# A decoder block: the right half of the output projection token tile by token tile, with the router, the top four and the masks per tile beside it

### What does this kernel compute?

```python
D_MODEL, SEQ, N_EXPERTS, EXPERT_TOP_K = 1024, 512, 32, 4
def reference(x, ...):
    h = rmsnorm(x, norm_mix[l])
    ...
    mixed = (jax.nn.sigmoid(ga) * (y_attn @ w_attn_up[l])
             + jax.nn.sigmoid(gp) * (y_pool @ w_pool_up[l]))
    x = x + mixed @ w_out[l]
    h2 = rmsnorm(x, norm_ffn[l])
    x = x + expert_ffn(h2, w_router[l], b_router[l], w_gate_up[l], b_gate_up[l], w_down[l], b_down[l])
    return rmsnorm(x, norm_final)

def expert_ffn(h, w_router, b_router, w_gate_up, b_gate_up, w_down, b_down):
    logits = xt.astype(f32) @ w_router.astype(f32) + b_router.astype(f32)
    top_val, top_idx = lax.top_k(logits, EXPERT_TOP_K)
    gate = jax.nn.softmax(top_val, axis=-1)
    # tokens sorted by expert; for each block of rows of one expert:
    gu = xb.astype(f32) @ w_gate_up[e].astype(f32) + b_gate_up[e].astype(f32)
    g, u = gu[:, 0::2], gu[:, 1::2]
    g = jnp.minimum(g, SWIGLU_LIMIT)
    u = jnp.clip(u, -SWIGLU_LIMIT, SWIGLU_LIMIT)
    act = (u + 1.0) * (g * jax.nn.sigmoid(SWIGLU_ALPHA * g))
    return act @ w_down[e].astype(f32) + b_down[e].astype(f32)
    # times the gate, summed per token
```

### What was edited?

The right half of the projection runs tile after tile through all chunks. When a tile is done, its right half is added, turned (into one bank for four chunks) and routed while TensorE works on the next tile. In the router the token tile is the stationary side and the 32 columns of the router move, so logits come out with tokens on partitions and are not turned back. Top four and masks are made per tile. The pick of the first rows is in bfloat16, with a token's number as place in the tile and tile offset in two columns that are added afterwards. VectorE puts the gather's list ahead of the destinations, the gates and the low part of the first bias. The kept tiles (`h2T_right`, `h2N`, `hot`, `mask` and others) move into ring slots 4 to 7, so the loads of chunks 4 to 7 of expert 0 wait for the stage: chunk 4 for the router, 5 and 6 for the stored rows, 7 for the gates.

```diff
--- before.py
+++ after.py
-                    start_sel = place(a4, "start_sel", [P, 2, NT, CAP])
...
+                    start_sel = place(a4, "start_sel", [P, 2, NT, CAP], BF16)
+                    start_tok = place(a4, "start_tok", [P, 2, NT, 2], BF16)
...
+        hot = raw[:, 7, 0:NT * TOPE * E].rearrange("p (j e) -> p j e", e=E)
+        lg = raw[:, 7, 512:640].rearrange("p (t e) -> p t e", t=NT)
+        v8 = raw[:, 7, 640:672].rearrange("p (t n) -> p t n", t=NT)
@@ -464,21 +475,30 @@
 
             sp.wait_ge(piece_done, N_PROJ + N_UP)
             sp.wait_ge(mix_sum, N_UP)
-            for k in range(DOWN):
+            for k in range(4):
                 load_up(0, k, 0, k)
             sp.wait_ge(lo_done, N_PIECES)
             for k in range(4):
                 load_up(1, k, 1, k - 4)
+            for t in range(NT - 1):
+                sp.wait_ge(h2_ready, t + 1)
+                sp.dma_start(h2_t[t], h2N[:, t, :]).then_inc(h2_stored, 16)
             sp.wait_ge(out_mm, 2)
             for q in range(4):
                 c0 = (q // 2) * (F2 // 2)
                 sp.dma_start(bias_u_raw[E * q:E * q + E, :], b_gate_up[0][:, c0:c0 + F2 // 2]).then_inc(bias_in, 16)
             for q in range(3):
                 sp.dma_start(bias_d_raw[E * q:E * q + E, :], b_down[0]).then_inc(bias_d_in, 16)
-
-            for t in range(NT):
-                sp.wait_ge(h2_ready, t + 1)
-                sp.dma_start(h2_t[t], h2N[:, t, :]).then_inc(h2_stored, 16)
+            sp.wait_ge(h2_ready, NT)
+            sp.dma_start(h2_t[NT - 1], h2N[:, NT - 1, :]).then_inc(h2_stored, 16)
+            sp.wait_ge(router_mm, NT)
+            load_up(0, 4, 0, 4)
+            sp.wait_ge(h2_stored, 16 * NT)
+            load_up(0, 5, 0, 5)
+            load_up(0, 6, 0, 6)
+            sp.wait_ge(g_ready, 1)
+            sp.wait_ge(payload_ready, 1)
+            load_up(0, 7, 0, 7)
             for k in range(4, DOWN):
                 load_up(1, k, 1, k - 4)
             for k in range(4):
...
-            pool.wait_ge(route, 3 * NT + 7)
             pool.wait_ge(start_ready, 1)
             first_gather(0)
             choose_up(0, 0)
...
+                s.activation(h2T_right[:, :, t * P:(t + 1) * P], ps[:, right_bank(t), :].rearrange("p (c n) -> p c n", c=4),
+                             ACT.Copy).then_inc(right_kept, 1)
             act.wait_ge(bias_one, 1)
             s.activation(bias_u[:], bias_u_raw, ACT.Copy).then_inc(bias_hi, 1)
-            act.wait_ge(route, 3 * NT + 2)
+            act.wait_ge(out_mm, 2)
+            act.wait_ge(route, 1)
             for t in range(NT):
                 s.activation(ex[:, t, :], v8[:, t, 0:TOPE], ACT.Exp, bias=nv0[:, t:t + 1],
                              accum_out=exs[:, t:t + 1]).then_inc(exp_gate, 1)
@@ -899,6 +915,7 @@
                     xe_high(u + 1, DOWN - 4)
 
             ehi(0, 0)
+            act.wait_ge(g_ready, 1)
...
-            for t in range(NT):
+            dve.wait_ge(x2_left, 1)
+
+            def x2_rest(t):
+                dve.wait_ge(out_right, t + 1)
                 v_.tensor_tensor(X[:, t, T:D], X[:, t, T:D], ps[:, t, :], ALU.add).then_inc(x2_right, 1)
-            turned_out(5)
-            turned_out(7)
-            dve.wait_ge(x2_left, 1)
-            dve.wait_ge(x2_right, NT)
-            for t in range(NT):
+
+            def h2_rows(t):
+                dve.wait_ge(x2_right, t + 1)
                 dve.wait_ge(rstd_ready, NT + t + 1)
                 v_.scalar_tensor_tensor(h2N[:, t, :], X[:, t, :], rstd[:, 1, t:t + 1], g_ffn[:], ALU.mult, ALU.mult)\
                   .then_inc(h2_ready, 1)
...
+            def choose_four(t):
+
+                dve.wait_ge(router_mm, t + 1)
+                v_.scalar_tensor_tensor(lg[:, t, :], ps[:, 4, t * E:(t + 1) * E], rstd[:, 1, t:t + 1], br[:],
+                                        ALU.mult, ALU.add).then_inc(logits_kept, 1)
+                dve.wait_ge(logits_kept, t + 1)
+                v_.max(v8[:, t, :], lg[:, t, :]).then_inc(topk_step2, 1)
+                dve.wait_ge(topk_step2, 4 * t + 1)
+                v_.max_index(i8[:, t, :], v8[:, t, :], lg[:, t, :]).then_inc(topk_step2, 1)
+                dve.wait_ge(topk_step2, 4 * t + 2)
+                v_.tensor_copy(i4[:, TOPE * t:TOPE * t + TOPE], i8[:, t, 0:TOPE]).then_inc(topk_step2, 1)
+                dve.wait_ge(topk_step2, 4 * t + 3)
+                v_.tensor_tensor(hot[:, TOPE * t:TOPE * t + TOPE, :], e_row[:].unsqueeze(1).to_broadcast([P, TOPE, E]),
+                                 i4[:, TOPE * t:TOPE * t + TOPE].unsqueeze(2).to_broadcast([P, TOPE, E]), ALU.is_equal)\
+                  .then_inc(topk_step2, 1)
+                dve.wait_ge(topk_step2, 4 * t + 4)
+                v_.tensor_reduce(mask[:, t, :], hot[:, TOPE * t:TOPE * t + TOPE, :].rearrange("p k e -> p e k"), AX_X,
+                                 ALU.max).then_inc(mask_ready, 1)
+
+            x2_rest(0)
+            x2_rest(1)
+            h2_rows(0)
+            x2_rest(2)
+            h2_rows(1)
+            choose_four(0)
+            h2_rows(2)
+            choose_four(1)
+            x2_rest(3)
+            choose_four(2)
+            h2_rows(3)
+            choose_four(3)
             v_.tensor_scalar(nv0[:], v8[:, :, 0], -1.0, None, ALU.mult).then_inc(route, 1)
...
+            dve.wait_ge(mask_ready, NT)
+            v_.tensor_tensor(start_tok[:], tok2[:].unsqueeze(1).to_broadcast([P, 2, NT, 2]),
+                             mask[:, :, 0:2].rearrange("p t e -> p e t").unsqueeze(3).to_broadcast([P, 2, NT, 2]), ALU.mult)\
+              .then_inc(start_step, 1)
             dve.wait_ge(pos_mm, 1)
...
-            dve.wait_ge(route, 3 * NT + 6)
+            dve.wait_ge(start_mm, 1)
+            v_.tensor_copy(start_two[:], ps[0:CAP, 5, 0:4].rearrange("p (e two) -> p e two", two=2)).then_inc(start_step, 1)
+            dve.wait_ge(start_step, 4)
+            v_.tensor_tensor(start_tab[:], start_two[:, :, 0], start_two[:, :, 1], ALU.add).then_inc(start_ready, 1)
+            dve.wait_ge(route, 2)
             v_.tensor_tensor(prod[:].rearrange("p (t k) e -> p t k e", t=NT),
-                             hot[:].rearrange("p (t k) e -> p t k e", t=NT),
+                             hot.rearrange("p (t k) e -> p t k e", t=NT),
                              dpos[:].unsqueeze(2).to_broadcast([P, NT, TOPE, E]), ALU.mult).then_inc(route, 1)
+            dve.wait_ge(route, 3)
+            v_.tensor_reduce(dest_f[:], prod[:], AX_X, ALU.add).then_inc(route, 1)
+            dve.wait_ge(route, 4)
+            v_.tensor_copy(dest[:], dest_f[:]).then_inc(route, 1)
+            dve.wait_ge(exp_gate, NT)
+            v_.reciprocal(exr[:], exs[:]).then_inc(route, 1)
+            dve.wait_ge(route, 6)
+            dve.wait_ge(payload_set, 1)
+            v_.tensor_tensor(payload[:, :, 2].bitcast(F32).rearrange("p (t k) -> p t k", t=NT), ex[:],
+                             exr[:].unsqueeze(2).to_broadcast([P, NT, TOPE]), ALU.mult).then_inc(payload_ready, 1)
+
             def bias_low(q):
                 r = slice(E * q, E * q + E)
                 dve.wait_ge(bias_hi, 1)
                 v_.tensor_tensor(bias_u[r, :], bias_u_raw[r, :], bias_u[r, :].bitcast(F32), ALU.subtract)\
                   .then_inc(bias_lo, 1)
 
-            bias_low(1)
-            dve.wait_ge(start_mm, 1)
-            v_.tensor_copy(start_tab[:], ps[0:CAP, 5, 0:2]).then_inc(start_ready, 1)
-            dve.wait_ge(route, 3 * NT + 7)
-            v_.tensor_reduce(dest_f[:], prod[:], AX_X, ALU.add).then_inc(route, 1)
-            dve.wait_ge(route, 3 * NT + 8)
-            v_.tensor_copy(dest[:], dest_f[:]).then_inc(payload_ready, 1)
-
             def elo(u, off):
 
                 dve.wait_ge(ehi_done, u * STEP + (off + 1))
@@ -1236,14 +1267,15 @@
 
             elo(0, 0)
 
...
+            bias_low(1)
             bias_low(3)
...
             v_.tensor_reduce(found[:, 0:2], pick2[:], AX_X, ALU.add).then_inc(extra_fill, 1)
+            dve.wait_ge(g_turned, 1)
             xe_low(0)
             dve.wait_ge(extra_mm, 1)
...
-            for n in range(2):
+            def turn_x2(bank, col, c, t):
+
+                return nc.tensor.transpose(ps[:, bank, col * P:(col + 1) * P], X[:, t, c * P:(c + 1) * P], ident[:])
+
+            def turn_right(t):
+
+                pe.wait_ge(x2_right, t + 1)
+                if t < 3:
+                    pe.wait_ge(h2T_act if t == 1 else h2T_dve, 1 + (t + 1) // 2 if t != 1 else 2)
+                else:
+                    pe.wait_ge(right_kept, 1)
+                for c in range(KC // 2, KC):
+                    last = turn_x2(right_bank(t), c - KC // 2, c, t)
+                last.then_inc(right_turned, 1)
+
+            def route_left(t):
+
+                for c in range(KC // 2):
+                    last = m_(ps[:, 4, t * E:(t + 1) * E], h2T(c)[:, t * P:(t + 1) * P], wr[:, c, :],
```

(175 more changed lines are left out.)

### Where does the old version spend its time?

How to read it: one execution, slowest core, us unless ns; L and a number is a source line. 1 busy time by engine, 2 the same in 40 slices (tenths; PEclk the granted TensorE clock), 3 DMA queues, 4 the chain that set the end, 5 groups by cost and what they waited for, 6 DMA issues and landing times.

```text
span 1565.5 us, 19499 instructions
## 1 busy us (share of the span) xinstructions
PE 1476.7 (94%) x6820; PEld 1056.6 (67%) x6820; DVE 1209.5 (77%) x875; ACT 1024.4 (65%) x791; POOL 354.0 (23%) x296
## 2 busy tenths in 40 slices
PE   6998889995999999999999999999999999999983
PEld 5876667873666666766676666766676666676662
DVE  4478773617887888888888888888888888888881
ACT  4243564313676777777777777777777777777771
POOL 2150000005613222222222322222222222232212
PEclk9999799997999999999999999999999999999996
DMA  7311112263799999999999999999999999999943
GB/s 246 108 56 64 54 55 108 107 269 125 280 390 366 372 371 381 381 380 381 377 372 379 381 376 378 377 377 386 375 376 369 380 382 375 385 380 378 380 136 123
DMA packets 101455, 467.11 MB, mean 298 GB/s; under 512 B 14241, under 2 KB 14753, under 8 KB 68657
## 3 DMA queue, kind: packets, MB, share of 16 engines
q1 hardware_dynamic: 91088, 439.01, 73.0%
q0 software_dynamic: 10336, 27.70, 7.3%
HBM read 447.08 MB, written 19.60 MB: 298 GB/s over the span
## 4 chain that ended last, share of the span: by engine, by line
PE 85%; DVE 6%; DMA 3%; ACT 3%; issue 2%; POOL 1%; SPq 0%; POOLq 0%; ACTq 0%; PEldq 0%; DVEq 0%
PE ps L1342 26%; PE ps L1344 26%; PE ps L1343 26%; PE ps L1564 1%; PE ps L1581 1%; PE ps L1572 1%; DVE score L1043 1%; DVE top L1041 1%; DMA late_dram<-xy,y_tab 1%; DVE score L1025 1%; DMA late_dram<-X 1%; PE ps L1426 1%; ACT whi L744 1%; DMA xy<-h_dram,gather_tab 1%; DVE wlo L968 1%
## 5 line engine op out<-in xcount | busy, mean ns | idle before, releaser
L1214 DVE TENSOR_TENSOR lo<-raw,hi 128x2048 fp32r<-128x2048 f32 x384 | 874.3, 2290 | 175.6 <-ACT hi L859 175.5
L859 ACT ACTIVATE hi<-raw 128x2048 fp32r<-128x2048 f32 x384 | 735.7, 1916 | 204.1 <-PE ps L1344 203.1
L1342 PE MATMUL ps<-hi,xeh 128*96 128x512 f32 x1024 | 408.3, 399 | 0.0
L1344 PE MATMUL ps<-hi,xel 128*96 128x512 f32 x1024 | 403.2, 394 | 0.0
L1343 PE MATMUL ps<-lo,xeh 128*96 128x512 f32 x1024 | 403.0, 394 | 0.0
L1342 PEld LDWEIGHTS ps<-hi,xeh 128*96 128x96 f32 x1024 | 165.8, 162 | 79.8 <-DVE lo L1214 11.4
L1344 PEld LDWEIGHTS ps<-hi,xel 128*96 128x96 f32 x1024 | 165.9, 162 | 72.1
L1343 PEld LDWEIGHTS ps<-lo,xeh 128*96 128x96 f32 x1024 | 166.1, 162 | 67.1
L1342 PE MATMUL ps<-hi,aTh 128*96 128x512 f32 x512 | 204.9, 400 | 5.5 <-DVE aTl L1233 5.5
L1344 PE MATMUL ps<-hi,aTl 128*96 128x512 f32 x512 | 202.7, 396 | 0.0
L1343 PE MATMUL ps<-lo,aTh 128*96 128x512 f32 x512 | 202.4, 395 | 0.0
(11 more groups left out here) (220 smaller groups left out, 1346.5 us busy)
## 6 DMA issues: line engine op xcount, KB each, us to landing
raw<-in_w_gate_up_dram SPq DMA_DIRECT2D x256, 1024.0 KB, 7.8
raw<-in_w_down_dram SPq DMA_DIRECT2D x128, 1024.0 KB, 7.6
wraw<-in_w_in_dram SPq DMA_DIRECT2D x7, 2048.0 KB, 7.8
wraw<-in_w_out_dram SPq DMA_DIRECT2D x2, 2048.0 KB, 7.9
gates<-in_x_dram SPq DMA_DIRECT2D x4, 512.0 KB, 5.2
wraw<-in_w_attn_up_dram SPq DMA_DIRECT2D x2, 1024.0 KB, 5.1
wraw<-in_w_pool_up_dram SPq DMA_DIRECT2D x2, 1024.0 KB, 7.3
X<-in_x_dram SPq DMA_DIRECT2D x4, 512.0 KB, 5.0
```

The lines of the kernel that those rows point to most:

```text
L859: s.activation(hi[:, half_of(off), :], raw[:, slot_of(off), :], ACT.Copy).then_inc(ehi_done, 1)
L1214: v_.tensor_tensor(lo[:, half_of(off), :], raw[:, slot_of(off), :], hi[:, half_of(off), :].bitcast(F32), ALU.subtract).then_inc(elo_done, 1)
L1342: m_(o, ah, bh, start=start, stop=False)
L1344: return m_(o, al, bh, start=False, stop=stop)
```

### How fast was the old version?

| | |
|---|---|
| time, median of three runs | 1568.84 us |
| profiled execution, its time / its span | 1567.08 / 1565.5 us |
| TensorE busy over the span | 1476.7 us, 94% |
| VectorE / ScalarE / GpSimd busy | 1209.5 / 1024.4 / 354.0 us |
| TensorE busy, 348.00 to 356.00 us | 7.40 of 8.00 us |
| TensorE busy, 364.00 to 372.00 us | 2.03 of 8.00 us |
| TensorE busy, 372.00 to 380.00 us | 2.65 of 8.00 us, granted clock 0.50 |
| TensorE busy, 520.00 to 700.00 us | 180.00 of 180.00 us, granted clock 1.00 |
| first expert matmul | 388.71 us |

### What did the forecast say?

The prediction saw no engine saturated where the change acts, but short operations waiting for one another between projection and experts. Experts starting 6.8 us earlier gave 1568.8 - 6.8 = 1562.0 us, range 1557.0 to 1566.5.

### Faster or slower?

About level: a run takes 0.33% less time than it did.

The changed kernel takes 1562.31 us (median of 10 runs, 1558.63 to 1565.29), the kernel before 1569.24 us (median of 10, 1562.06 to 1571.57): ratio 0.9967, 95% interval 0.9952 to 0.9982, or 2.8 to 7.5 us. The forecast was 1562.0. The profiled execution took 1562.67 us, its span is 1561.0 us against 1565.5 before.

A forecast was written before the change was run, and what follows sets the result against it.

The forecast's parts named there:

- routing work moved under the projection: Router's right half and top four of tiles 0 to 2 go under the projection; masks at 363.4, 6.3 us earlier.
- the first gather: Behind the masks: its issue moves from 374.8 to about 366, and its rows are there near 374.5.
- The forecast was 6.8 us: At the first expert matmul: the experts start near 381.9 us, 6.8 us earlier than before.
- the end of the projection: TensorE's right half of the projection ends 2 us later, at 357.4, with three turns and two router parts ahead.
- the left router part: Router's left part, 3.62 us before: perhaps half a microsecond saved there.
- the estimated 6 us: From projection end to masks: addition, square, copy, last turn and router part, row scaling, one tile's top four, about 6 us.
- a gather that no longer waits for the destinations: Behind the masks: the gather need not wait for the destinations, so its issue moves to about 366 us.
- the 2 us that the forecast put in without a row: Behind the masks: picks in bfloat16 take perhaps 2 us off.
- the other strand of work: Exponentials, gates, biases and extra-block search, ending at 384.1 us before, move by 6 to 8 us; the later strand decides.
- what the stage gives back should reach the end almost whole: After the first expert matmul the experts keep TensorE busy in every slice, so the 6.8 us reach the end.
- The forecast's way to a slower kernel: Four weight loads beside the gather delay its rows some 11 us or starve the first expert: about 1573 us; slower 0.07.

The follow-up runs named there:

- early constants alone: Kernel before, with the pick's two constant tables in their own places and their three GpSimd index fills among the first constants: 1568.47 us, ratio 1.0009.

### Why was the prediction right, and where its account was not?

The forecast time, 1562.0 us, was met (1562.31 us), but one step of the account failed, one wait was misread and two terms were mis-sized.

- **Main cause, as forecast: routing work moved under the projection.** With the right router part and the top four of two tiles put back behind the projection, and all else as changed, the kernel took 1567.22 us, 4.9 us more, and its first expert matmul started 2.7 us later, counted from VectorE's addition of the projection's left half, which the change does not touch. The whole change brings that matmul 6.3 us forward by this count: 4.1 us from earlier masks, 1.6 us between the masks and the first gather, 0.6 us between the gather's issue and the turning of its rows. The forecast was 6.8 us.
- **Mis-sized: the end of the projection.** With turns and router parts put between its matmuls it was to come 2 us later and came 4.25 us later, counted from that addition. Three turns take 0.60 us each and two router parts 0.98 us each, 3.8 us in all, and the left router part saves nothing (3.66 us in 32 short pieces, 3.62 us in 8 long ones); the other 0.5 us are not traced. From there to the last mask it took the estimated 6 us (358.24 to 364.2), so the masks gained 4.1 us in place of 6.3.
- **Mis-sized, with one wait misread: the first gather.** It was to go out 8.8 us earlier and went out 5.7 us earlier from the same count (7.1 us by the clock of the two profiles). Of the missing 3.1 us, 2.2 lie in the masks and 0.9 between masks and gather, which took 3.5 us in place of 2.6. The forecast counted on a gather that no longer waits for the destinations, and the profile does name `dest_f` as what ended GpSimd's idle time in the kernel before. But the code there waits for the stored rows, for the product ahead of the destinations (`prod`, done at 372.4 us) and for the gather's list (`start_tab`, done at 373.86 us), not for the destinations. The gather went out 0.9 us behind the list in both kernels, so that wait had nothing to give. What is left is the pick: its matmuls took 0.95 us in place of 2.72, near the 2 us that the forecast put in without a row, and adding its two columns took 0.2 us back. This is read from the rows; no run has the bfloat16 pick alone. The rows landed in 8.6 us, forecast with 8.4 us at the slowest. By its numbers the forecast let the other strand of work (gates, biases, the search for extra blocks) end last; in the run the rows did, and TensorE waited 9.9 us for them.
- **Wrong: "what the stage gives back should reach the end almost whole".** Of 6.3 us at the first expert matmul, 2.8 us were left when TensorE turned the rows of the fourth expert (the fourth turn). A store of the residual, a scatter and a gather follow each other ahead of that turn, behind GpSimd's clip of the second expert's outputs; they took 13.9 + 10.9 + 9.3 us in place of 11.7 + 8.9 + 8.9, and TensorE waited 6.2 us in place of 1.9. With the store moved ahead of that clip in both kernels the wait is gone, and the distance at the fourth turn is 6.8 us. So the forecast saw the steady stage, in which TensorE never idles, but not the start of it, where a chain of transfers ended last.
- **The forecast's way to a slower kernel did not come.** Four weight loads that now run beside the first gather might have held up its rows by some 11 us. With these late loads alone the kernel before took 1568.95 us (ratio 1.0007), and in the changed kernel the gather landed in 8.6 us against 8.4 before.
- **The agreement is better than the account behind it.** The two profiled runs differ by 4.5 us in span: 1.4 us lie ahead of the change, where moving its constants alone gained nothing (ratio 1.0009, 0.9990 to 1.0027), 2.8 us between the addition and the fourth turn, the rest behind it. The medians differ by 6.9 us with an interval of 2.8 to 7.5 us, which holds 4.5 as well. What the medians have beyond the 2.8 us no trace shows, so it is in part luck that the number was met to 0.3 us.

Still open is why the three transfers take longer after the change. In the 12 us from the start of the last store in the chain 4.7 MB move in both kernels, at 395 GB/s before and 393 after, and the weight loads are issued at the same distances from it. But they land later: the last weight load ahead of that store landed 5.4 to 5.7 us after its issue in the three traces with the routing of the kernel before and the stores left late, and the store took 11.4 to 11.7 us; in the three with the changed routing the load landed after 7.4 to 9.6 us and the store took 13.9 to 15.3 us. So more of the weights was still under way when the store began; what makes the loads lag is not shown. One more difference: a 16 KB packet of the instruction queue falls 5 to 7 us ahead of the store's start in the three traces of changed kernels and 7 us behind it in the other three; whether it matters no run shows. The Trainium skill, "DMA: Bandwidth & Descriptors", section "Issuing engines are not separate DMA queues", says that transfers started by different engines share the same 16 DMA engines and interleave. The traces agree: the last four weight loads ahead of the store land 4.9 to 5.4 us after issue in the kernel before and 5.9 to 7.4 us in the changed one, and the next four, beside the store, after 8.7 to 10.7 us in both.

### What carries over to other kernels?

Where a stage is a string of short operations behind a big matmul, ordering the matmul by tiles lets most of the string run under it; count the turns and small matmuls that then stand in the matmul's own way. A gain at the start of the next stage is worth what the next chain of transfers lets through, so look past the first matmul for the wait that ends last there: moving the four stores of the residual ahead of that clip took 8.8 us off the unchanged kernel (interval 5.3 to 11.3, of which the traces show 3.8) and 7.6 us more off the changed one (1562.31 to 1554.68, in different rounds), no less than the change itself. Where a profile names what ended a wait, read in the code which value of the semaphore is waited for. And count from a point that the change can't touch before two profiles are subtracted.

### What was not expected of the hardware?

The first eight expert matmuls of the kernel before follow each other at 0.43 us, those of the changed kernel at 0.23 us from the second on. Before, TensorE had stood idle for 1.9 us ahead of the bias matmuls and the granted clock was 0.50 from 380 to 390 us, the lower of its two levels (1.2 and 2.4 GHz); after, it worked without such a gap from 376.3 us on, and the clock was 0.97 from 380 to 390 us. From the first expert matmul to the second expert's clip it then took 57.3 us in place of 58.2.

The wait for the rows of the fourth expert cost more than its own length. After 1.9 us of waiting in the kernel before and 6.2 us in the changed one TensorE worked on at a granted clock of 0.51, from 484.3 to 487.7 us and from 479.6 to 483.0 us, and the next turn of rows came 37.0 us later in both. With the stores ahead of the clip the clock was 1.00 there and the turns came 35.4 us apart. It was 1.00 as well in the kernel before with the late loads alone and with the early constants alone, which waited 1.6 and 1.4 us.
